# Softmax denominators on TensorE, and 25 adaLN pieces as row products on VectorE

### Which function is being tuned?

```python
for i in range(DEPTH):                                # DEPTH = 2
    sh1, sc1, g1, sh2, sc2, g2 = modulation(c, ada_w[i], ada_b[i])   # silu(c) @ w + b, 6 x 1024
    hx = modulate(rmsnorm(x, norm_w[i, 0]), sh1, sc1)
    dx = attention_mixer(...) if i == 0 else pool_mixer(...)
    x = x + g1 * dx
    x = x + g2 * conv_ffn(modulate(rmsnorm(x, norm_w[i, 1]), sh2, sc2), ...)
return rmsnorm(x, final_norm)

s = einsum('bqkgd,bskd->bkgqs', q, k) * HEAD_DIM ** -0.5
p = softmax(s)                                        # the denominators of the title
o = einsum('bkgqs,bskd->bqkgd', p, v)
```

### What was edited?

- **Denominators.** `dacc` and its adds on DVE and POOL are gone, and with them ACT's wait for them. Instead `weigh` first issues 4 matmuls that multiply the exponentials by 32 columns of ones, each in another group of 32 columns of PE, and so adds over keys and partitions in PSUM bank 6. For the first pair of heads ACT takes the logarithm and spreads exp(-log) to the head's partitions in 8 activations of 32 x 294 during steps 11 to 13; for the second pair PE spreads it with 4 matmuls against columns of the identity behind the first part of `project_out`, and DVE multiplies out of PSUM in two halves.
- **adaLN pieces.** PE takes 8 units (8 to 15) in stage 2, two for each of the four query blocks; ACT and POOL take 7 (16 to 22, `V_UNIT`) in stage 3; DVE takes 14 (23 to 36) in stage 4 at the steps `S_AT` and 11 (37 to 47) in stage 6, for blocks 1 to 11. PE has no unit in stage 4. `csb` is loaded and put through silu ahead of stage 3's units, with a table load on each side of it.
- **Tokens block by block.** One buffer `xb[b]` for each block of 256 tokens in place of `xall`, so each token DMA writes one run of 8 KB per partition; block 0 and `wk` come in one DMA each and not in four.
- **Order on ACT.** Queries of the first pair and keys of head 0 are split before the last query block's normalization, and keys are split head by head.
- **x_adds** on POOL also waits until DVE's `x_scaled` of the same block is done.
- **SP's order** has five units more ahead of FFN slot 1, and five fewer behind it.

```diff
-N_ROWWISE = 16
+N_ROWWISE = 25
-        Q_GROUP = [8, 9, 10, 11]
-        V_UNIT = [3, 3, 5, 5, 7, 7, 9, 9]
+        Q_GROUP = [[8, 9, 10, 11], [12, 13, 14, 15]]
+        V_UNIT = [3, 3, 3, 5, 5, 7, 7]
-        S_AT = [(1, 2, 3, 4), (6, 7, 8, 9), (14, 15, 16, 17)]
+        S_AT = [0, 1, 2, 4, 5, 7, 8, 10, 11, 13, 14, 15, 17, 18]
...
@@ pool, x_adds @@
                 pool.wait_ge(xsq_ready, 4 + b)
+                if b < NKB:
+                    pool.wait_ge(xs_dve, 4 + b)
...
@@ pool, the steps of the scores @@
-            for s in range(2 * KT):
-                if t >= 1 and s not in DEN_DVE:
-                    pool.tensor_tensor(dacc[jp][0][:, :], src[:, :], pr[s % 2][0][:, :], ALU.add).then_inc(dacc_l, 1)
...
@@ scalar @@
+            query_copied(NB - 1)
+            queries_high(0)
+            keys_high(0)
+            rstd_of(NB - 1)
+            rows_out(R_Q + 1)
+            keys_high(1)
+            queries_high(1)
+            keys_high(2)
+            keys_high(3)
...
-                        act.wait_ge((dacc_l, dacc_u)[a], sums_of(s - 2))
+                if s == KT:
+                    den_logs(0)
+                if KT < s < O0_AT:
+                    for i in range(8 * (s - KT - 1) // 3, 8 * (s - KT) // 3):
+                        den_spread(i)
+            den_logs(1)
+            act.activation(dinv[:, :], dln[:, :], ACT.Exp, scale=-1.0).then_inc(rden_ready, 1)
...
@@ vector, the steps of the scores @@
-                    dve.tensor_tensor(dacc[jp][1][:, :], src[:, :], pr[s % 2][1][:, :], ALU.add).then_inc(dacc_u, 1)
+                if s in S_AT:
+                    unit(S0 + S_AT.index(s))
...
@@ tensor, weigh @@
+                for a in range(2):
+                    for n in range(2):
+                        q = (2 * a + n) * QR
+                        pe.matmul(ps[q:q + QR, DEN_BANK, 0:HQ], ones[:, 0:QR], pr[s % 2][a][:, n * HQ:(n + 1) * HQ],
+                                  start=t == 0, stop=t == KT - 1, skip_group_check=True)
+                if t == 0 and jp:
+                    pe.wait_ge(o_copied, jp)
```

295 lines of the change are left out of this document (133 added, 162 removed).

### What did one profiled run look like?

The page is one execution under the profiler, slowest core; times in us unless marked ns, Lnnn a source line. Parts: engine busy times, 40 slices in busy tenths (PEclk is TensorE's granted clock), DMA queues, the critical chain, the costliest instruction groups (busy, mean ns, idle before and its releaser), DMA issues.

```text
span 594.3 us, 9039 instructions; the slowest of 8 cores (578.4 to 594.3 us)
## 1 busy us (share of the span) xinstructions
PE 521.5 (88%) x3558; PEld 446.3 (75%) x3558; DVE 346.4 (58%) x622; ACT 224.3 (38%) x462; POOL 160.9 (27%) x112
## 2 busy tenths in 40 slices
PE   2789968994799898999979999988897869999996
PEld 1576857883587564566979999877897859999995
DVE  1251398752797334155147765555437598999885
ACT  2133745426827632243142222111135434233344
POOL 0141434004528932131010000000004492444430
PEclk9989987886687787699989999999898989999999
DMA  8999991141033579954999999999998006999920
GB/s 219 295 332 304 299 330 52 65 149 71 0 144 131 215 261 319 340 190 152 325 326 313 326 354 336 340 345 336 345 334 310 1 27 231 310 322 312 319 111 36
DMA packets 22362, 141.49 MB, mean 238 GB/s; under 512 B 1952, under 2 KB 8368, under 8 KB 9904
## 3 DMA queue, kind: packets, MB, share of 16 engines
q1 hardware_dynamic: 22288, 140.91, 70.8%
q10 hardware_dynamic: 32, 0.00, 0.0%
HBM read 140.38 MB, written 0.52 MB: 237 GB/s over the span
## 4 chain that ended last, share of the span: by engine, by line
PE 43%; DVE 25%; DMA 16%; ACT 11%; issue 3%; SPq 1%; POOL 1%; ACTq 1%; DVEq 0%
DMA ada<-ada_dram 16%; PE ps L1462 9%; DVE w_lo L1044 6%; PE ps L1191 6%; PE ps L1471 5%; PE ps L1223 4%; PE ps L1139 4%; DVE gt L1060 4%; PE ps L1362 3%; PE ps L1419 3%; DVE cv L1052 2%; ACT ada L627 2%; PE ps L1347 2%; DVE cv L1053 2%; PE ps L1348 1%
## 5 line engine op out<-in xcount | busy, mean ns | idle before, releaser
L1462 PE MATMUL ps<-h,slot 128*128 128x147 f32 (+1 forms) x1408 | 178.0, 285 | 6.3 <-DVE h L1033 3.3
L1462 PEld LDWEIGHTS ps<-h,slot 128*128 128x128 f32 x1408 | 175.4, 193 | 8.8 <-issue 7.3
L510 POOL TENSOR_TENSOR slot<-slot,gate_rows 128x1024 f32<-128x1024 f32 x22 | 54.3, 2480 | 45.5 <-DMA slot<-ffn_dram 44.9
L761 ACT ACTIVATE sg<-cv 128x145 f32<-128x145 f32 (+1 forms) x44 | 14.1, 320 | 125.4 <-DVE cv L1053 125.4
L755 ACT ACTIVATE cu<-ps,cst 128x145 f32<-128x145 f32 (+1 forms) x88 | 37.7, 459 | 54.2 <-PE ps L1462 54.2
L1471 PE MATMUL ps<-gt,slot 128*128 128x145 f32 x352 | 49.3, 295 | 9.2 <-DVE gt L1064 9.1
L1471 PEld LDWEIGHTS ps<-gt,slot 128*128 128x128 f32 x352 | 46.2, 195 | 10.8 <-DVE gt L1064 10.8
L490 POOL TENSOR_TENSOR h<-x,rb 128x588 f32<-128x588 f32 (+2 forms) x3 | 4.6, 1542 | 178.0 <-ACT rb L529 178.0
L1052 DVE SCALAR_TENSOR_TENSOR cv<-ps,cst,cu 128x145 f32<-128x145 f32 (+1 forms) x88 | 31.3, 355 | 27.6 <-ACT cu L755 26.9
L1223 PE MATMUL ps<-wv,xall 128*128 128x256 f32 x160 | 45.0, 437 | 0.0
L1139 PE MATMUL ps<-ada,cpad 128*32 128x256 f32 x384 | 30.8, 450 | 16.2 <-DMA ada<-ada_dram 16.2
(11 more groups left out here) (188 smaller groups left out, 850.7 us busy)
## 6 DMA issues: line engine op xcount, KB each, us to landing
slot<-ffn_dram SPq DMA_DIRECT2D x44, 1536.0 KB, 12.5
ada<-ada_dram SPq DMA_DIRECT2D x48, 1024.0 KB, 16.3
xall<-xk_dram SPq DMA_DIRECT2D x4, 1024.0 KB, 19.7
wq<-wq_dram SPq DMA_DIRECT2D x1, 4096.0 KB, 20.3
wo<-wo_dram SPq DMA_DIRECT2D x2, 2048.0 KB, 16.4
xall<-xk_dram SPq DMA_DIRECT2D x4, 256.0 KB, 13.3
wk<-wk_dram SPq DMA_DIRECT2D x4, 256.0 KB, 14.1
wv<-wv_dram SPq DMA_DIRECT2D x1, 1024.0 KB, 20.6
```

Source lines behind the costliest of these rows:

```text
L510: pool.tensor_tensor(w, w, gate_rows[:, :], ALU.mult).then_inc(wg_ready, 1)
L1462: mm = pe.matmul(ps[:, 2 * (g % 2) + z, 0:w], slot[g % NS][:, c:c + P], h[:, k, a:b], start=k == 0, stop=k == FT - 1)
```

### How long did it take before?

| | us |
|---|---|
| median of 3 runs (lowest, highest) | 595.55 (590.41, 596.66) |
| profiled execution: time | 596.07 |
| its slowest core (core 5), first to last instruction | 594.3 |
| its fastest core (core 2) | 578.4 |
| PE busy on core 5 | 521.5 (88%) |
| DVE busy | 346.4 (58%) |
| ACT busy | 224.3 (38%) |
| POOL busy | 160.9 (27%) |
| DMA | 141.49 MB, mean 238 GB/s |

### Did it help?

Faster: a run takes 3.4% less time than it did.

| us | before | after |
|---|---|---|
| median (lowest, highest) of 4 runs each, taken together | 596.11 (590.41, 597.06) | 573.15 (571.84, 574.02) |
| ratio, 95% interval | | 0.9655 (0.9569, 0.9740) |
| profiled execution, slowest core | 594.3 (core 5) | 570.1 (core 4) |
| PE busy | 521.5 | 516.9 |
| DVE, ACT, POOL busy | 346.4, 224.3, 160.9 | 325.3, 227.5, 141.9 |

The account below looks back on a forecast made before the run. It took PE, ACT and DVE in relay to bound stages 1 to 3, PE plus stalls stage 4, PE then late weights stage 6. Terms of -27.2 took core 5's 594.3 to 567.1, forecast 568.4 us (8 in 10: 556 to 580).

Parts of the forecast that it names:

- stage 1: Stage 1: POOL's wait keeps its adds apart from DVE's scaling, DVE gaining in each block; -2.0 us (-4 to +7).
- stage 2 and head: Stage 2 and head of stage 3: PE's added units cost 4.3 us, ACT's new order gives back 3.1 to 4.6; 0.
- end of stage 3: End of stage 3: ACT's last two units no longer hold the first exponentials, one fewer is left for POOL; -3.3 us.
- stage 4: Stage 4: units leave PE, denominators come onto it, steps of 3.01 or 3.48 us; 77.35 becomes 65.7, -11.6 us.
- stage 6: Stage 6: five fewer units behind slot 1, so weights hardly hold up the 6.00 us blocks; -11.3 us (-13 to -7).
- the second rival: Stage 1: POOL's new wait becomes the bound, adds 7 us later; +7 in place of -2, 577 us; chance 0.09.
- The merged first loads save nothing: Stage 1: contiguous token loads and merged first loads save nothing, as PE, ACT and DVE behind them set the pace.
- I take 9 steps low: Stage 4: 9 steps at the low clock and 10 at full clock, as in the earlier trace, 61.4 us together.
- The first: Stage 4: weights land late and the stage keeps its old length, 580 us in all; chance 0.09.
- The third: Stage 4: the denominators' 32-column matmuls don't run four at once, 2.28 us for 0.59; +34, 602 us; chance 0.03.
- The fourth, the clock: TensorE's clock: low stretch gone, 552 us, chance 0.05; or low clock holding through stage 6, 607 us, chance 0.04.
- The granted clock moved to other stages: Whole kernel: a sign that the prediction would be wrong, the granted clock moving to other stages; no size given.

Follow-up runs that it names:

- `a_again`: The changed kernel run again unchanged, on the chip where the kernel before takes 593.92 us; 575.91 us, ratio 0.970.
- `a_first_loads_in_four_2`: The changed kernel with token block 0 and `wk` loaded in four pieces each, POOL's wait kept; 577.7 us, ratio 0.9741 to the kernel before.
- `a_nowait_poolw`: The changed kernel without POOL's wait in `x_adds` and with `poolw` loaded behind slot 16; 582.38 us against 596.04 for the kernel before.
- `a_combined`: The changed kernel without POOL's wait, with block 0 and `wk` in four pieces each and `poolw` behind slot 16; 583.59 us.
- `b_pool_wait`: The kernel before with only POOL's wait for `x_scaled` in `x_adds` added; 620.18 us against 623.27, ratio 0.9945.
- `a_no_pool_wait`: The changed kernel without POOL's new wait for `x_scaled`; 599.76 us, on a chip where the kernel before takes 620.05.
- `a_old_split_order`: The changed kernel with ACT's old order, all queries normalized before the splits of keys and queries; 578.39 us, ratio 0.975 to the kernel before.
- `b_stage4_units_light`: The kernel before with stage 4's twelve units loaded as one eighth of their bytes (modulation partly wrong); 612.71 us against 623.27, ratio 0.9834.

### Why was the prediction right or wrong?

In each line: predicted; measured on cores without the stretch, from rows 1 and 3 of the table, which are of two chips; and from the first traces' slowest cores (5 before, 4 after), on which the prediction was made.

| term | predicted | without | slowest |
|---|---|---|---|
| stage 1 | -2.0 | 105.6 - 107.1 = -1.5 | +3.9 |
| stage 2 and head | 0 | +3.4 - 3.9 = -0.5 | +4.8 - 5.0 = -0.2 |
| end of stage 3 | -3.3 | -2.4 | -2.0 |
| stage 4 | -11.6 | -13.7 | -16.3 |
| to stage 6 | +1.0 | +1.1 | +1.0 |
| stage 6 | -11.3 | -7.5 | -9.3 |
| rest | 0 | +0.9 | -1.3 |
| sum | -27.2 | -23.7 | -24.2 |

The medians fell by 23.0 us; the forecast was 4.8 too low, inside its range.

- **Stage 1: the size of the step was right, the way to it only in part.** First query projection, in brackets the first values product before it, on cores without the stretch (the left of the first line and the right of the second are from the chip of 594 us, the others from that of 596):

| | block 0 and `wk` in one piece each | in four pieces each |
|---|---|---|
| POOL waits | 105.6 (33.5), `a_again` | 103.6 (31.4), `a_first_loads_in_four_2` |
| POOL doesn't wait | 107.7 (36.4), `a_nowait_poolw` | 106.7 (34.8), `a_combined` |

  The wait gives 2.1 us in the changed kernel and 2.3 in the one before (`b_pool_wait`), the 2 that the step counted. But the step had DVE gain in block after block. The gain is at block 0 alone, 2.9 us (3.9 in the kernel before), and behind it the wait takes back 0.8 (1.6). PE stands 1.6 us for POOL's adds once on core 0 of `a_again`: that is the second rival, in small. So the 2 of the sum was met partly by luck. "The merged first loads save nothing" missed: in one piece each they cost 2.0 us with the wait and 1.0 without.

  What turned -1.5 into +3.9 on the slowest core is the clock: the 0.81 stretch moved from 92.5 to 35.5 and now covers this stage. Nor was the slow-down of DVE beside POOL removed everywhere. The four `x_scaled` of core 4 take 2.54 (at 34.0, beside POOL's adds of block 0) and then 1.13 to 1.14, for 4.96, 4.98, 3.23 and 1.14 before. And POOL's adds of block 3, which start at 79.66, now run beside the rope:

```profile
78.39 1.13 DVE L859 TENSOR_SCALAR xb<-xb,nA 128x256 f32<-128x256 f32 x4
...
80.22 2.36 DVE L903 TENSOR_TENSOR kg<-kg,tab 128x512 f32<-128x512 f32 x1
82.50 1.75 DVE L904 TENSOR_TENSOR krot<-krot,tab 128x512 f32<-128x512 f32 x1
84.29 1.10 DVE L905 TENSOR_TENSOR kg<-kg,krot 128x512 f32<-128x512 f32 x1
```

  Before, the same three took 1.03, 1.21 and 0.69. (They take 2.42, 1.75 and 1.10 in `a_no_pool_wait` too, so the wait alone did not bring them together.) The Trainium skill, in "GPSIMD Engine Reference", section "Specifications", says that GpSimd shares its way into SBUF with VectorE, and that it contends with VectorE's instructions that have two SBUF inputs or run in a 2-port mode. By that rule the trace agrees: these three products have two SBUF inputs.
- **Stage 2 and head: right**, both halves in size: +3.4 at the full clock (4.8 with the stretch) for the three more units ahead of the last query projection and a row sum, against 4.3 counted at the low one; 4.0 given back in the head by the order, against 3.1 to 4.6, of which "maxima" takes back 1.3 (`a_old_split_order`). **End of stage 3: right.** The table cuts at the first scores, the prediction at the first exponential; by that cut it is 202.1 - 152.7 = 49.4 for 201.4 - 149.0 = 52.4, so -3.0, and stage 4 has 264.1 - 202.1 = 62.0 for 77.35, so -15.4.
- **Stage 4: the steps after were right, the clock and what the stage gains from were not.** The round of denominators measured 0.63 to 0.64 for 0.59, the step 3.07 for 3.01. "I take 9 steps low" failed: on core 4 all were at full clock, and 65.7 less those 9 x 0.47 is 61.5, close to the 62.0 measured. The prediction also took the low clock as a price of before. Cores with and without the stretch took 79.4 and 79.7: with it PE was busy for 74.5 and idle for 4.9, without it busy for 71.4 and idle for 8.2, since weights set the pace of both. On PE the trade itself brings nothing (12 units of 1.03 out, 20 rounds of 0.64 in: -12.4 and +12.8). One core without the stretch before (2) and after (`a_again`, 0), over stage 4:

```profile
191.20:268.20 77.00, 69.68 (x554) 43.26 (x552) 31.09 (x32) 31.20 (x59) 29.63 (x23) 0.93 0.77 260
188.80:254.80 66.00, 64.72 (x498) 37.77 (x496) 40.24 (x65) 28.47 (x51) 6.50 (x5) 0.97 0.89 302
```

  In the mean of such cores half of the 13.7 us is idle time of PE (8.2 to 1.3) and half its busy time (71.4 to 64.7), which fell because the mean granted clock rose from 0.90 to 0.97. Both come in part from the same place: on core 2 before, PE stood 4.5 us for a unit's weights, and that unit then took 1.79 us where the next took 1.07. So 7.7 us came with the weights' bytes alone (`b_stage4_units_light`, on the chip of 623 us). The remaining 6 were not taken apart by a run.
- **Stage 6: the mechanism right, the term mis-sized**, -7.5 to -9.3 for -11.3. The length after was right on average: 146.4 - 11.3 = 135.1, measured 135.3. Two things made the gain smaller. Core 5, on which the sum was made, had the longest stage 6 of the eight (146.4, mean 144.0); and units come later than the sum had it. DVE's waits for them were to be near nothing and are 7.8 to 13.0 us by core. On three cores that reaches PE: it stands 2.3 us on core 4, 1.1 on core 0 and 0.8 on core 3, whose stages 6 are the three longest (137.1, 136.5, 136.0, the others 134.0 to 135.6). Why units are later on these cores is open; `poolw`, a unit's size ahead of them, is not it.
- **The rivals.** The first did not come, but is some two us away. The second came in small, 0.8 us for 7, behind a larger gain. The third is refuted by 0.64 a round. The fourth, the clock, was the one to weigh more: it was told as "gone" or "through stage 6", and what happened was a move of the same stretch. Its price was too high as well: 16 us were taken from two cores, and between the means of four and four it is 9.4. "The granted clock moved to other stages" stands among the prediction's own signs of being wrong, and it came. So did `x_scaled` at 2.54 and DVE's waits in stage 6. The forecast of the whole was near all the same, partly by luck. The stretch costs a core about as much at its new place as at the old one (10.6 for 9.4 us), which nothing in the prediction said. On the slowest core stage 1 came out 5.9 us above its term and stage 4 4.7 below, and the two nearly cancel.

The move is a part of the change's result. Where the stretch starts at 172, as in `a_combined`, it costs 579.8 - 558.3 = 21.5 us and not 10.6, and that kernel is 10.3 us faster than the one before on its chip, where the changed kernel is 18.0. Before, the piece of the stretch over stage 4 cost nothing, because weights set the pace there; after the change it would. Of the kernels tried on the chips of 594 and 596 us that leave nothing out, none has a lower median than the changed kernel's 575.91 (577.70, 578.39, 582.38 and 583.59), but three of them ran on the chip of 596 us, where it was not run beside them.

### What carries over to other kernels?

Compare cores of one execution that differ in granted clock before comparing kernels: they price the clock stage by stage, and the other terms are then read on the undisturbed ones. A stage that waits for weights, as stage 4 did before, can pay nothing for a low clock. Once the weights are out of the way both the clock and PE's work begin to count, and the next load to come late stands close behind. An early edit can pay or cost more by where the low clock then falls than by itself: here a wait on POOL gave 2 us, and with and without it the stretch cost 10.6, 16.0 and 21.5 us in three kernels of nearly the same work. And a term of the right size is not yet a step that is understood: look at where in the stage the gain came.
